# Compressed attention: in each step of the mixing, the values of the third step back come ahead of the turns of the second step back

### What is the reference?

```python
def nsa_group(q, k_cmp, v_cmp, k_slc, v_slc, k_win, v_win, gates, ...):
    ...
    # compressed branch: 31 pooled keys and values for the whole sequence
    pc = jax.nn.softmax(jnp.where(valid_c, sc, NEG_INF), axis=-1) * valid_c
    o_cmp = jnp.einsum('bghqn,bngd->bqghd', pc, vc)
    # selected branch: with 512 tokens all 8 blocks are selected
    ps = jax.nn.softmax(jnp.where(mask_s, ss, NEG_INF), axis=-1)
    o_slc = jnp.einsum('bghqk,bgqkd->bqghd', ps, vg)
    # window of 512 tokens: with 512 tokens this too is causal attention
    pw = jax.nn.softmax(jnp.where(mask_w, sw, NEG_INF), axis=-1)
    o_win = jnp.einsum('bghqk,bkgd->bqghd', pw, vwb)
    o = g[0] * o_cmp + g[1] * o_slc + g[2] * o_win

merged = jnp.concatenate([rms_norm_2(attn), rms_norm_2(conv)], axis=-1)
return merged @ w_out
```

### What does the change do?

In the loop of TensorE's list the call of `turn(s - 2)` moves behind the block with `compressed_values` and `values(s - 3)`. Nothing is added or removed, and the lists of the other engines stay as they are.

```diff
@@ -1888,12 +1888,12 @@
             half_sums()
         if s == 8:
             half_spread()
-        if 2 <= s < N_STEPS + 2:
-            turn(s - 2)
         if s >= 3:
             if group_starts(s - 3):
                 compressed_values(STEPS[s - 3][0])
             values(s - 3)
+        if 2 <= s < N_STEPS + 2:
+            turn(s - 2)
```

### What did one profiled run look like?

How to read it: one execution, slowest core, us unless ns; L and a number is a source line. 1 busy time by engine, 2 the same in 40 slices (tenths; PEclk the granted TensorE clock), 3 DMA queues, 4 the chain that set the end, 5 groups by cost and what they waited for, 6 DMA issues and landing times.

```text
span 3247.3 us, 39346 instructions
## 1 busy us (share of the span) xinstructions
PE 3192.2 (98%) x15820; PEld 2625.2 (81%) x15820; DVE 1183.0 (36%) x1727; ACT 1176.5 (36%) x1388; POOL 1465.8 (45%) x1112
## 2 busy tenths in 40 slices
PE   8999999999999999999999999999999999999998
PEld 7878888888888888888786888888888877788887
DVE  6534431344434212210757522114221385752212
ACT  4544432433434223322427433224322342742322
POOL 4335444433554445445460354454444383054443
PEclk9999999999999999999999999999999999999999
DMA  4212222211222222222320132232222242022222
GB/s 148 79 53 104 103 91 105 107 65 65 91 96 98 104 102 92 103 92 103 127 107 27 52 109 98 92 116 90 92 98 101 86 161 74 14 91 91 103 98 97
DMA packets 46233, 302.55 MB, mean 93 GB/s; under 512 B 5392, under 2 KB 7440, under 8 KB 10784
## 3 DMA queue, kind: packets, MB, share of 16 engines
q1 hardware_dynamic: 41040, 292.79, 25.0%
q10 hardware_dynamic: 5072, 7.96, 0.8%
HBM read 296.54 MB, written 2.10 MB: 92 GB/s over the span
## 4 chain that ended last, share of the span: by engine, by line
PE 91%; DVE 6%; ACT 2%; issue 1%; DMA 0%; SPq 0%; DVEq 0%; ACTq 0%
PE main L424 74%; PE main L441 3%; PE main L566 2%; PE main L1906 1%; PE misc L484 1%; PE main L525 1%; ACT b_p L2060 1%; PE main L526 1%; PE misc L525 1%; PE main L530 1%; PE misc L526 1%; PE misc L530 1%; DVE b_p L2282 1%; ACT b_pT L2052 1%; DVE b_flat L2145 1%
## 5 line engine op out<-in xcount | busy, mean ns | idle before, releaser
L2378 POOL TENSOR_TENSOR w_lo<-stage,w_hi 128x512 fp32r<-128x512 f32 x1104 | 1459.9, 1355 | 1747.3 <-ACT w_hi L636 1747.2
L424 PE MATMUL main<-h_hi,w_lo 128*128 128x512 f32 x2456 | 967.4, 394 | 8.1 <-DVE val L2092 5.6
L424 PE MATMUL main<-h_lo,w_hi 128*128 128x512 f32 x2456 | 961.2, 391 | 0.0
L424 PE MATMUL main<-h_hi,w_hi 128*128 128x512 f32 x2456 | 961.1, 391 | 0.0
L636 ACT ACTIVATE w_hi<-stage 128x2048 fp32r<-128x2048 f32 x276 | 525.0, 1910 | 423.6 <-DMA stage<-in_w 422.8
L424 PEld LDWEIGHTS main<-h_hi,w_lo 128*128 128x128 f32 x2456 | 464.8, 189 | 111.5 <-issue 6.2
L424 PEld LDWEIGHTS main<-h_hi,w_hi 128*128 128x128 f32 x2456 | 464.3, 189 | 97.5
L424 PEld LDWEIGHTS main<-h_lo,w_hi 128*128 128x128 f32 x2456 | 464.9, 189 | 95.9 <-issue 0.5
L424 PE MATMUL main<-hid_hi,w_lo 128*128 128x512 f32 x1168 | 454.5, 389 | 0.0
L424 PE MATMUL main<-hid_lo,w_hi 128*128 128x512 f32 x1168 | 454.4, 389 | 0.0
L424 PE MATMUL main<-hid_hi,w_hi 128*128 128x512 f32 x1168 | 454.4, 389 | 0.0
(11 more groups left out here) (337 smaller groups left out, 3170.3 us busy)
## 6 DMA issues: line engine op xcount, KB each, us to landing
stage<-in_w SPq DMA_DIRECT2D x276, 1024.0 KB, 4.8
x<-in_xT SPq DMA_DIRECT2D x4, 512.0 KB, 7.7
out_x<-x ACTq DMA_DIRECT2D x4, 512.0 KB, 2.7
stage<-in_w SPq DMA_DIRECT2D x4, 256.0 KB, 7.9
b_r<-sq ACTq DMA_DIRECT2D x4, 256.0 KB, 7.2
b_r<-sq ACTq DMA_DIRECT2D x4, 255.5 KB, 8.2
ev_ws<-in_ev_ws ACTq DMA_DIRECT2D x1, 512.0 KB, 8.3
b_pos<-in_pos ACTq DMA_DIRECT2D x2, 256.0 KB, 2.6
```

Of the source, the lines that this page charges most:

```text
L424: last = pe.matmul(acc[:, m, :], w[a], r[b], start=start and k == 0 and j == 0, stop=stop and k == nk - 1 and j == 2)
L2378: last = e.tensor_tensor(c.w_lo[:, s, k:k + 2, :].rearrange("p k n -> p (k n)"), c.stage[:, s, k * CW:(k + 2) * CW], c.w_hi[:, s, k:k + 2, ...
```

### What were the times without the change?

| | us |
|---|---|
| median of 3 runs | 3246.95 |
| the runs | 3243.42 to 3251.70 |
| the profiled execution, its own time | 3249.04 |
| its span, first to last instruction | 3247.3 |
| TensorE busy | 3192.2 (98%) |
| ScalarE, VectorE, GpSimd busy | 1176.5, 1183.0, 1465.8 |

### What happened to the run time?

The kernel needs nearly the same time, 0.22% more.

The changed kernel takes 3252.49 us (median of 20 runs, 3243.29 to 3261.36), the kernel before 3245.51 us in as many runs beside it (3240.03 to 3251.99). The ratio is 1.0022 with a 95% interval of 1.0013 to 1.0030: slower by 7.0 us, between 4.2 and 9.7. The forecast was 3251 us and 4.1 us slower, so time and sign were right, and by this interval the loss is at the least as large as forecast.

What follows compares the result with a forecast made beforehand. TensorE's large products, untouched by the change, were taken to bound nearly the whole kernel. Per mixing 1.0 + 0.8 + 0.25 = 2.05 us, +4.1 for both, gave 3246.95 + 4.1 = 3251.05, said as 3251; range 3245 to 3260 us.

Steps and rivals of the forecast that it cites:

- the prediction's own sign: Each of the two mixing stretches at about 74.0 us with the same busy sums; below 72 us would be wrong.
- Term 1: At s = 6 the turn of step 4 starts 1.03 us late, delaying ScalarE's copies and then VectorE: 1.0 us per mixing.
- The start: `compressed_values` and `values(0)` fill the step 1 turn's wait, but `half_sums` at s = 5 waits for VectorE: gain 0.
- A rule weighed: A change of array shape costs some 0.09 us; hooks at s = 5 and 8 add one each; TensorE has room.
- Is `values` held up?: `values` after turn and scores: 0.3 us left after the copies, so no wait while ScalarE is free; price 0.
- Term 2: At s = 11 the turn of step 9 delays `scores(12)`; VectorE's pause grows from 0.78 to 1.6 us: 0.8 us.
- Term 3: At the end, `values` plus half a turn, 1.72 us, exceeds ScalarE's 1.54 three times: 0.25 us, bounds 0 and 0.54.
- TensorE waits at s = 5: `half_sums` at s = 5 waits for VectorE's sum L2290, which was to come when it came before; gain 0.
- No change: Rival: ScalarE's 7 us of idle time per mixing makes up the late copies; 3247 to 3249 us, chance 0.15.
- faster: Rival: `values` fills 2.4 us of TensorE's waits before turns per mixing, giving 3242 us; chance 0.08.
- the filled wait of step 1: The step 1 turn's wait for VectorE, first of four totalling 2.4 us per mixing, filled but taken back at s = 5.
- Slower by the ring: Rival, steps 16 to 23: copies wait for turn, turn for `values`, `values` for copies; 3258 or 3265 us, chance 0.17.

Runs made afterwards that it cites:

- the repetition: The changed kernel run once more beside the kernel before: mixings 75.02 and 76.25 us, ratio 1.0012 (1.0002 to 1.0023).
- the first experiment: `values` ahead of `turn` only up to s = 10, old order from s = 11, against the kernel before: mixings 73.20 and 74.77 us, ratio 1.0017.
- the first comparison: The changed kernel against the kernel before, 20 runs each: ratio 1.0022, mean granted clock 0.9936 against 0.9946.
- two groups: Follow-up runs of edited kernels, each group on its own chip beside the kernel before: clock 0.9936, 0.9935, 0.9935 with the long pause, 0.9946 and 0.9947 before.
- the third: Group with matmuls in the pause, the changed kernel again and three gaining moves again, beside the kernel before: clock 0.9942 for the changed kernel, 0.9941 before.

### Why was the prediction right?

**The time and the sign.** Right: 3251 forecast, 3252.5 measured; +4.1 us forecast, +7.0 measured (4.2 to 9.7), and +3.9 (0.7 to 7.5) in the repetition. By the traces the waits alone are 2 x 2.69 = 5.4 us, which lies in both intervals. That the two times agree within 1.5 us is partly luck: the forecast started from 3246.95, the median of 3 runs, and that of 20 is 3245.51, 1.4 lower, while the change was forecast 2.9 too small. And the prediction's own sign, stretches of 74.0 us with the same busy sums, did not come: they are 76.22 and 77.81, with more busy time on TensorE.

**Term 1, forecast 1.03 us, measured 1.24.** The mechanism is as written: the turn of step 4 late by the time of `values(3)`, an unbroken piece on ScalarE, VectorE's wait up from 1.42 to 2.46. The additional 0.2 come from "The start", which was put at a gain of 0. `half_sums` starts 12.14 us into the mixing, not 12.03. "The start" says that VectorE waited for ScalarE's squares before the change. It did not: they ended at 1730.39 and the sum of L2289 starts at 1731.83, right behind VectorE's own work. Now the squares are 1.5 us later, and VectorE does wait for them, 0.40 us; L2289 starts 0.10 later in the mixing. The pause of TensorE grows by more than that, from 1.36 to 1.85, since TensorE comes to it 0.38 us earlier. And from `half_sums` to `scores(6)` TensorE takes 3.03 us (1736.96 to 1739.99 in the first experiment), not 2.94 (1733.82 to 1736.76). Timeline of the kernel before, then of the first experiment:

```profile
1733.82 1.05 PE L484 MATMUL misc<-ones,acc 128*128 128x1 f32 x8 [1.36 <-DVE acc L2290]
...
1736.96 1.05 PE L484 MATMUL misc<-ones,acc 128*128 128x1 f32 x8 [1.85 <-DVE acc L2292]
...
1739.99 1.13 PE L1775 MATMUL main<-b_k,b_qr 64*128 64x512 f32 x4
```

This 0.09 is the price of one more change of shape that stood in "A rule weighed"; the sentence that TensorE has room for it at both places was wrong for s = 5, where the next turn is on the chain. The Trainium skill's rule (TensorEngine Tiling (Array Packing), Key Properties), that a change of tiling mode drains TensorE, was nearer there.

*Is `values` held up?*, which was put at no wait while ScalarE is free, leaves out the place where ScalarE is not free: in the changed kernel `values(6)` at s = 9 waits 0.83 us for the copies. That costs nothing, since VectorE binds there: in the first experiment the 1.24 us of s = 8 are still 1.24 at the last `values`.

**Term 2, forecast 0.8, measured 0.80 and 0.81,** shown by putting it in alone and by taking it out alone.

**Term 3, forecast 0.25 within 0 and 0.54, measured 0.64 to 0.65.** The ring through TensorE is there as written, but the term was mis-sized, and its bound too. ScalarE's copies in the kernel before, then in the changed one with the `values` that wait for them:

```profile
1774.07 1.08 ACT L2052 ACTIVATE b_pT<-misc 128x512 f32<-128x512 f32 x2
1777.96 1.08 ACT L2052 ACTIVATE b_pT<-misc 128x512 f32<-128x512 f32 x2
1780.89 1.07 ACT L2052 ACTIVATE b_pT<-misc 128x512 f32<-128x512 f32 x2
1783.38 1.08 ACT L2052 ACTIVATE b_pT<-misc 128x512 f32<-128x512 f32 x2
...
1770.48 1.09 ACT L2052 ACTIVATE b_pT<-misc 128x512 f32<-128x512 f32 x2
1774.51 1.09 ACT L2052 ACTIVATE b_pT<-misc 128x512 f32<-128x512 f32 x2
1777.45 1.07 ACT L2052 ACTIVATE b_pT<-misc 128x512 f32<-128x512 f32 x2
1778.58 1.09 PE L1797 MATMUL misc<-b_pT,b_va 128*64 128x128 f32 x16 [0.16 <-ACT b_pT L2052]
1780.30 1.09 ACT L2052 ACTIVATE b_pT<-misc 128x512 f32<-128x512 f32 x2 [0.24 <-PE misc L1786]
1782.93 0.66 ACT L2052 ACTIVATE b_pT<-misc 128x256 f32<-128x256 f32 x2
```

These are the copies at s = 18 to 21, and in the changed kernel at s = 22 too. Between s = 20 and 21 they start 2.85 us apart and not 2.49, so 0.36 is lost and not the 0.18 of the sum. The sum let `values` start when the next exponential does, 0.96 after the copies' start; they start 1.13 after it, because the copies end 1.07 after their start and 0.06 more pass up to `values`. Between s = 21 and 22 another 0.14 is lost (2.63 and not 2.49). Such a short step behind wide copies comes twice, not three times as the prediction counted: the copies at s = 22 are narrow. The last 0.14 is lost at s = 19, which the sum did not look at: TensorE's own work there, turns, scores, compressed values and `values`, 1.08 + 1.06 + 0.93 + 0.97 = 4.04 us, is longer than ScalarE's 3.89 with the take-out of the finished block (1774.07 to 1777.96). Together 0.36 + 0.14 + 0.14 = 0.64.

**What the sum left out: the clock.** "TensorE waits at s = 5" was costed as time only. That a pause half a us longer would more often be followed by half the clock stood nowhere in it. In the two mixings of the profiled execution it cost 4.7 us, more than any term. How much it adds to the median stays open: about 3 us by the clocks of the first comparison and two groups, nothing by those of the third.

**The rivals.** *No change* and *faster* are out: the interval excludes 1, and the filled wait of step 1 was taken back at s = 5 as argued. *Slower by the ring* named the right place and the right mechanism, and its price for a bare `values` did not arise: at s = 24 to 26 `values` does wait 0.8 us each time, but VectorE and ScalarE are not held up by it there. What came close to this rival's 3258 were single executions with falls.

### What carries over to other kernels?

In a pipeline of several engines written out by hand, put on the shared engine first what another engine waits for, and let the work whose result nobody wants soon be the filling; moving the filling ahead makes the other part late by the whole length of the filling wherever it was ready, and that costs time where its consumer has no slack (1.0 us at s = 6, nothing at s = 13 to 16), though no instruction is added. Look for the places where the engine waits for something outside the pattern (here `half_sums` and `half_done`) and decide the order there one by one: at s = 5 the filling belongs ahead of the wait, at s = 11 behind the turn. And when a change makes a pause of TensorE longer, look at the granted clock behind it in several executions, since one may show it and the next not.

### What was not expected of the hardware?

TensorE's clock falls to half behind a pause of 1.85 to 2.08 us in 7 of 10 mixings, behind one of 1.36 us in 1 of 6, and in none of 10 where the pause was split or filled; a fall lasts some 3.4 or 6.8 us and costs TensorE half of that. That the length of the pause matters is shown by these counts only; which of the long pauses is followed by a fall, no run tells. In the six profiles that have the new order at the end of the mixing, two of twelve ends show a fall, which starts behind the first two of three waits of 0.8 to 0.9 us that lie close together; in the fourteen ends without these waits there is none. That is too few to be sure, and that these waits cause it was not tested. A change of the array's shape between two groups costs about 0.09 us, seen now where it stands on the chain.
